# Seven block products in place of eight for the retention's and the merge's products

### What is the reference?

```python
h = rmsnorm(x, norm1_g) * (1.0 + sc1) + sh1                  # (256, 1024)
(..., cq, ck, cv, cg, ga, gb, gc) = split_cols(h @ w_in)      # cq, ck: 1024 columns; cv, cg: 2048; gc: 1024

def retention(q, k, v, g):                                    # 4 heads, 256 wide for q and k, 512 for v
    qr, kr = rot(q), rot(k) * (C_QK_DIM ** -0.5)              # rotary
    o = ((qr @ kr.T) * decay, causal) @ v                     # per head, written here without the chunks
    return silu(g) * rmsnorm(o)

o_c = retention(cq, ck, cv, cg)                               # (256, 2048)
merged = (sigmoid(ga) * (o_a @ w_branch_a) + sigmoid(gb) * (o_b @ w_branch_b)
          + sigmoid(gc) * (o_c @ w_branch_c))                 # w_branch_c: (2048, 1024)
x = x + gt1 * (merged @ w_out)                                # w_out: (1024, 1024)
# then rmsnorm, a router and 32 experts
```

### Which lines change?

Two by two blocks: with A the activations (token tile i, half h of the depth) and B four weight blocks (half of the depth, 512 columns), each pair of column blocks is computed with seven block products and sums of blocks in place of eight block products. `ActSums` holds the four sums of activation blocks, in a ring slot borrowed for the retention (11 slots remain), in the space of v for the output product, in scratch for the merge. `Seven` does the products and the sums of weights, which are made in place in the ring: the first sum by GpSimd, T2 and T4 by VectorE, the last by GpSimd for q, k and the first block of v, and by VectorE for the others. Partial results are copied from PSUM by ScalarE and joined by VectorE. The turned form holds a 128 x 128 weight block and streams 128 tokens. The products converted are q, k, v, g, gate and output of the retention and the merge's. The gate's seven stand beside the heads as 2, 2, 2 and 1. The rotary step now reads q and k from SBUF. The merge's transposes take the quarters in another order, its first block product ahead of the last of them.

```diff
+class ActSums:
+    S3, S1, S2, S4 = range(4)
...
+    def add(self, eng, steps, j):
+        S, A = self.home, self.block
+        out = S[:, j, :, :]
+        if j == self.S3:
+            steps(eng.tensor_tensor(out, A(0, 0), A(1, 0), ALU.subtract))
+        elif j == self.S1:
+            steps(eng.tensor_tensor(out, A(1, 0), A(1, 1), ALU.add))
+        elif j == self.S2:
+            steps(eng.tensor_tensor(out, S[:, self.S1, :, :], A(0, 0), ALU.subtract))
+        else:
+            steps(eng.tensor_tensor(out, A(0, 1), S[:, self.S2, :, :], ALU.subtract))
+        eng.sem_inc(self.net.sem("acts_summed"), 1)
...
+class Seven:
...
+    def quarter(self, pe, bank, units, act, first, last):
+        half = self.kt // 2
+        if self.turned:
+            for m in range(4):
+                out = bank[:, m * P:(m + 1) * P]
+                for k in range(half):
+                    w = self.net.slot(units[k // 4]).rearrange("p (k n) -> p k n", k=4)
+                    mm = pe.matmul(out, w[:, k % 4, m * P:(m + 1) * P], act(k), start=first and m == 0 and k == 0,
+                                   stop=k == half - 1, skip_group_check=True)
+            return mm
+        for k in range(half):
+            w = self.net.slot(units[k // 4]).rearrange("p (k n) -> p k n", k=4)
+            mm = pe.matmul(bank[:, :], act(k), w[:, k % 4, :], start=first and k == 0, stop=k == half - 1,
+                           skip_group_check=True)
+        return mm
...
+    def run(self, pe, name, banks=range(BANKS)):
...
+        if name == "P1":
+            for u in self.B00:
+                net.await_unit(pe, u)
+            self.Y = T.open(pe, (key, "Y"), banks)
+            self.quarter(pe, self.Y, self.B00, self.block(0, 0), True, False).then_inc(parts, 1)
+        elif name == "P7":
+            pe.wait_ge(wide, self.n + 1)
+            act = self.summed(pe, ActSums.S3)
+            self.W = T.open(pe, (key, "W"), banks)
+            self.quarter(pe, self.W, self.B01, act, True, False).then_inc(parts, 1)
+        elif name == "P2":
+            for u in self.B10:
+                net.await_unit(pe, u)
+            pe.wait_ge(snaps, self.count("P1"))
+            T.close((key, "Y"), self.quarter(pe, self.Y, self.B10, self.block(0, 1), False, True))
+        elif name == "P3":
+            for u in self.B11:
+                net.await_unit(pe, u)
+            act = self.summed(pe, ActSums.S4)
+            self.Z = T.open(pe, (key, "Z"), banks)
+            self.quarter(pe, self.Z, self.B11, act, True, False).then_inc(parts, 1)
+        elif name == "P6":
+            pe.wait_ge(down, 2 * self.n + 1)
+            act = self.summed(pe, ActSums.S2)
+            X = T.open(pe, (key, "X"), banks)
+            T.close((key, "X"), self.quarter(pe, X, self.B00, act, True, True))
+            net.release(self.B01, (key, "X"))
+        elif name == "P5":
+            pe.wait_ge(net.sem("last_summed"), self.n + 1)
+            pe.wait_ge(snaps, self.count("P3"))
+            act = self.summed(pe, ActSums.S1)
+            T.close((key, "Z"), self.quarter(pe, self.Z, self.B11, act, False, True))
+            net.release(self.B11, (key, "Z"))
+        elif name == "P4":
+            pe.wait_ge(down, 2 * self.n + 2)
+            pe.wait_ge(snaps, self.count("P7"))
+            T.close((key, "W"), self.quarter(pe, self.W, self.B10, self.block(1, 1), False, True))
+            net.release(self.B00 + self.B10, (key, "W"))
+
+    def run_all(self, pe, names=("P1", "P7", "P2", "P3", "P6", "P5", "P4")):
+        for name in names:
+            self.run(pe, name)
+
+    def first_sum(self, pool):
+        net = self.net
+        for u in self.B01 + self.B11:
+            net.await_unit(pool, u)
+        for a, b in zip(self.B01, self.B11):
+            net.po(pool.tensor_tensor(net.slot(a), net.slot(b), net.slot(a), ALU.subtract))
+        pool.sem_inc(net.sem("pool_summed"), 1)
...
+    def last_sum(self, eng, steps):
+        net = self.net
+        eng.wait_ge(net.sem("weights_summed"), 2 * self.n + 1)
+        eng.wait_ge(net.sem("part_ready"), self.count("P3"))
+        for a, b in zip(self.B11, self.B00):
+            steps(eng.tensor_tensor(net.slot(a), net.slot(a), net.slot(b), ALU.subtract))
+        eng.sem_inc(net.sem("last_summed"), 1)
...
 class Retention(Branch):
+    BESIDE = (("P1", "P7"), ("P2", "P3"), ("P6", "P5"), ("P4",))
...
     def tensor(self, pe):
         net, T = self.net, self.net.T
-        for key in ("ret_q", "ret_k"):
-            for b in range(2):
-                net.product_T(pe, (key, b), net.xT)
-        for b in range(4):
-            net.product(pe, ("ret_v", b), net.xT)
-        for b in range(4):
-            net.product(pe, ("ret_g", b), net.xT)
+        self.lent, self.lender = net.borrow_slot()
+        sums = self.sums = ActSums(net, net.xT, net.ring[:, self.lent * UNIT:(self.lent + 1) * UNIT])
+        for key, dst in (("ret_q", self.qT), ("ret_k", self.kT)):
+            Seven(net, key, sums, [dst[:, 4 * c:4 * c + 4, i * P:(i + 1) * P] for i in range(NT) for c in range(2)],
+                  turned=True).run_all(pe)
...
+        for b in range(2):
+            Seven(net, ("ret_v", b), sums, quarters(self.vv, b)).run_all(pe)
+        for b in range(2):
+            Seven(net, ("ret_g", b), sums, quarters(self.g, b)).run_all(pe)
...
-                self.gate_part(pe, g // 2, g % 2)
+                for name in self.BESIDE[g]:
+                    gate.run(pe, name, high)
...
-        self.tensor_branch(pe, self.catT, kt=16)
+        temps = [self.g[:, 0, c * 512:(c + 1) * 512] for c in range(3)]
+        self.out_sums = ActSums(net, self.catT, self.vv.rearrange("p i d -> p (i d)"), 16)
+        Seven(net, "ret_out", self.out_sums, [None] + temps, 16).run_all(pe)
...
     def gpsimd(self, pool):
         net, sm = self.net, self.small
+        pool.wait_ge(*self.lender)
+        self.sums.add_all(pool, net.po)
+        for n, key in enumerate(("ret_q", "ret_k", ("ret_v", 0), ("ret_v", 1), ("ret_g", 0), ("ret_g", 1),
+                                 ("ret_gate", 0))):
+            net.sevenths[key].first_sum(pool)
+            if n < 3:
+                net.sevenths[key].last_sum(pool, net.po)
         for j in range(8):
...
+        net.sevenths["ret_out"].first_sum(pool)
...
 class Merge(Phase):
+    ORDER = ((0, 0), (0, 1), (1, 1), (1, 0))
...
-        for c in range(2):
-            net.product(pe, ("merge_out", c), self.mT)
+        self.sums = ActSums(net, self.mT, self.sums_home)
+        out = Seven(net, "merge_out", self.sums, self.quarters)
+        for n, (i, c) in enumerate(self.ORDER):
+            if n == 3:
+                pe.wait_ge(self.s("mT_kept"), 1)
+                out.run(pe, "P1")
...
+        pe.wait_ge(self.s("mT_kept"), 3)
+        out.run_all(pe, ("P2", "P7", "P3", "P6", "P5", "P4"))
```

More of the change, by code:

```diff
@@ L169, in __init__ @@
         self.n_norms, self.xT_waits = 0, {}
+        self.n_act_sums, self.n_sevenths = 0, 0
+        self.sevenths = {}
     def sem(self, name):
@@ L213, in return_slots, with borrow_slot, hand_back, next_unit @@
         self.order = list(range(first, SLOTS)) + self.order
+    def borrow_slot(self):
+        s = self.order.pop(0)
+        return s, self.released[self.last[s]]
+    def hand_back(self, s, key):
+        b, k = self.T.jobs[key]
+        self.lent[s] = (self.T.ready[b], k + 1)
+        self.order.append(s)
+    def next_unit(self):
+        u = self.unit
+        self.unit += 1
+        self.place(u)
+        return u
+    def await_unit(self, eng, u):
+        eng.wait_ge(self.slot_loaded(u), 16 * (self.place_of[u][1] + 1))
     def place(self, u, turns=1):
@@ L302, in part, with __init__, block, add_all @@
         return mm
+class ActSums:
+    S3, S1, S2, S4 = range(4)
+    def __init__(self, net, actT, home, kt=KT):
+        self.net, self.actT, self.half = net, actT, kt // 2
+        self.home = home.rearrange("p (s k t) -> p s k t", s=4, k=kt // 2)
+        self.n = net.n_act_sums
+        net.n_act_sums += 1
+    def block(self, i, h):
+        return self.actT[:, h * self.half:(h + 1) * self.half, i * P:(i + 1) * P]
+    def add(self, eng, steps, j):
[10 more added lines that the diff above has]
+        eng.sem_inc(self.net.sem("acts_summed"), 1)
+    def add_all(self, eng, steps):
+        for j in range(4):
+            self.add(eng, steps, j)
+    def wait(self, pe, j):
+        pe.wait_ge(self.net.sem("acts_summed"), 4 * self.n + j + 1)
@@ new lines, with __init__, block, summed @@
+class Seven:
+    def __init__(self, net, key, sums, C, kt=KT, turned=False):
+        self.net, self.key, self.sums, self.C, self.kt, self.turned = net, key, sums, C, kt, turned
+        self.n = net.n_sevenths
+        net.n_sevenths += 1
+        us = [net.next_unit() for _ in range(kt // 2)]
+        q = kt // 8
+        self.B00, self.B10, self.B01, self.B11 = (us[n * q:(n + 1) * q] for n in range(4))
+        net.sevenths[key] = self
```

(246 more changed lines are left out.)

15 lines of the change are left out of this document (8 added, 7 removed).

### What did one profiled run look like?

One profiled execution on the slowest core, in us unless ns is written; L12 is line 12 of the kernel. 1 busy time (PEld: TensorE's weight loads), 2 busy tenths in 40 slices (PEclk: granted clock), 3 DMA queues, 4 the chain that ended last, 5 costly groups with the idle time before them and its releaser, 6 DMA issues.

```text
span 1913.7 us, 22236 instructions
## 1 busy us (share of the span) xinstructions
PE 1777.1 (93%) x7308; PEld 931.3 (49%) x7309; DVE 532.6 (28%) x1226; ACT 376.2 (20%) x690; POOL 171.3 (9%) x376
## 2 busy tenths in 40 slices
PE   7998998999989989999999999999999988898886
PEld 6644333867533348657765484444443323233232
DVE  7834202787430032421573130010140000000002
ACT  3343211223231120141321000111041110110101
POOL 0210221000012200000000000000001110110110
PEclk9899999999989989999999999999999999999998
DMA  9006599474439964324313434331458999999995
GB/s 378 26 1 265 236 420 418 172 292 188 166 114 414 422 268 165 135 99 153 122 54 144 159 149 153 155 132 55 176 199 357 422 422 422 422 422 422 422 422 236
DMA packets 70731, 468.88 MB, mean 245 GB/s; under 512 B 7880, under 2 KB 12656, under 8 KB 15360
## 3 DMA queue, kind: packets, MB, share of 16 engines
q1 hardware_dynamic: 66304, 457.56, 58.9%
q10 hardware_dynamic: 4352, 10.35, 1.5%
HBM read 466.82 MB, written 1.06 MB: 244 GB/s over the span
## 4 chain that ended last, share of the span: by engine, by line
PE 72%; DMA 17%; DVE 6%; ACT 2%; issue 2%; SPq 0%; POOL 0%; ACTq 0%; DVEq 0%; POOLq 0%
PE bank L255 18%; DMA ring_sb<-stream 17%; PE bank L268 14%; PE bank L2866 11%; PE bank L1828 4%; PE bank L2909 4%; PE bank L2876 4%; PE bank L2803 2%; PE bank L301 2%; PE bank L1027 1%; PE bank L2106 1%; PE bank L589 1%; PE bank L1017 1%; PE bank L1463 1%; PE bank L607 0%
## 5 line engine op out<-in xcount | busy, mean ns | idle before, releaser
L2866 PE MATMUL bank<-ring_sb,scratch_sb 128*64 128x512 f32 x1536 | 345.8, 597 | 56.0 <-DMA ring_sb<-stream 49.8
L268 PE MATMUL bank<-xT_sb,ring_sb 128*128 128x256 f32 x1216 | 264.5, 379 | 0.0
L2866 PEld LDWEIGHTS bank<-ring_sb,scratch_sb 128*64 128x64 f32 x1536 | 115.1, 137 | 282.0 <-issue 273.2
L268 PEld LDWEIGHTS bank<-xT_sb,ring_sb 128*128 128x128 f32 x1216 | 230.6, 190 | 33.6 <-issue 2.5
L255 PE MATMUL bank<-ring_sb,xT_sb 128*128 128x512 f32 x416 | 179.4, 592 | 0.0
L255 PE MATMUL bank<-ring_sb,scratch_sb 128*128 128x512 f32 x384 | 170.5, 606 | 7.3 <-ACTq L2470 3.9
L2909 PE MATMUL bank<-ring_sb,scratch_sb 128*64 128x512 f32 x768 | 171.9, 596 | 0.0
L3027 DVE TENSOR_TENSOR scratch_sb<-scratch_sb,bank 128x256 f32<-128x256 f32 (+1 forms) x32 | 17.7, 554 | 407.6 <-PE bank L2866 280.9
L255 PEld LDWEIGHTS bank<-ring_sb,xT_sb 128*128 128x128 f32 x416 | 78.9, 190 | 97.7 <-issue 97.3
L2876 PE MATMUL bank<-scratch_sb 128*128 128x512 f32 x256 | 123.7, 606 | 0.0
L255 PEld LDWEIGHTS bank<-ring_sb,scratch_sb 128*128 128x128 f32 x384 | 74.2, 194 | 100.2 <-issue 92.3
(11 more groups left out here) (412 smaller groups left out, 1588.4 us busy)
## 6 DMA issues: line engine op xcount, KB each, us to landing
ring_sb<-stream SPq DMA_DIRECT2D x432, 1024.0 KB, 11.3
rows_sb<-rows ACTq DMA_DIRECT2D x12, 512.0 KB, 4.7
xT_sb<-xT SPq DMA_DIRECT2D x2, 512.0 KB, 7.4
x_sb<-x SPq DMA_DIRECT2D x1, 1024.0 KB, 19.7
scratch_sb<-bias_by_distance ACTq DMA_DIRECT2D x1, 1024.0 KB, 5.2
out<-x_sb ACTq DMA_DIRECT2D x2, 512.0 KB, 2.6
scratch_sb<-decay ACTq DMA_DIRECT2D x1, 768.0 KB, 5.2
small_sb<-small SPq DMA_DIRECT2D x1, 640.0 KB, 10.8
```

The costliest lines, as they stand in the source:

```text
L268: mm = pe.matmul(t[:, m * SEQ:(m + 1) * SEQ], w[:, k % 4, n0:n0 + P], actT[:, k, :], start=k == 0, stop=k == kt - 1)
L2866: mm = pe.matmul(t[e * TILE:(e + 1) * TILE, :], self.xs[e][:, kk, :], ws[e][:, k, :], start=kk == 0, stop=kk == KT - 1, skip_group_check=True)
```

### How long did it take before?

| what | value |
| --- | --- |
| time, median of 3 runs | 1908.48 us (1907.45 to 1912.69) |
| span of the profiled execution, its own time | 1913.7 us |
| PE busy | 1777.1 us (93%), 7308 instructions |
| PE weight loads busy | 931.3 us (49%) |
| VectorE busy | 532.6 us (28%) |
| ScalarE busy | 376.2 us (20%) |
| GpSimd busy | 171.3 us (9%) |
| mean granted TensorE clock | 0.975 of full speed |
| HBM read | 466.82 MB, 244 GB/s over the span |

### Faster or slower?

The kernel now needs 1.2% less time.

The changed kernel took 1887.1 us (median of 4 runs, 1885.0 to 1891.1), the kernel before beside it 1910.6 us (1907.5 to 1914.5). The ratio is 0.9875 with a 95% interval of 0.9853 to 0.9898, about 23.5 us less. A second comparison, beside the experiments, gave 1891.5 against 1911.3 us, 0.9894 (0.9869 to 0.9919).

What follows compares the result with a forecast made beforehand. TensorE was taken to bound the retention and the merge; savings of 29 us less some 7 us for stalls and sums left 24 us, so 1884 us was forecast, range 1874 to 1897 us.

Steps and rivals of the forecast that it cites:

- The main step: Retention and merge: TensorE streams seven quarters of a block product in place of eight, each quarter worth 3.43 us.
- v and g: Two blocks of v and two of g: 4 x 3.43 = 13.7 us gained, about 1.5 us stall in the first v.
- q and k: Turned queries and keys: 26.9 us stand for 27.7 us each, with about 1.5 us of stall in each.
- The size of a record: In turned q and k: 0.12 us for a record of 128 columns, 0.217 us for one of 256.
- The gate and the copies behind it: Tail from the last attention matmul to the output product: 3.43 us less gate, copies no longer queue, about 4 us gained.
- The output product: Product of twice the depth: one eighth of 58.0 us, about 6.9 us gained, about 2 us back for late sums.
- The merge: Merge: 3.43 us, and its first quarter covers part of 3.2 us before its product; about 4.5 us gained.
- The 2 us for GpSimd's two late sums: Output product: GpSimd must make two sums of 2048 after a late weight block, costing about 2 us.
- The way to slower: GpSimd's sums take twice as long, every quarter waits some 0.5 us: over 35 us lost, 1920 us; slower 0.04.

### Why was the prediction right, and which terms were not?

**The main step, streaming time of the missing product, held.** In the kernel before, TensorE streamed almost without a gap through this part, so one block product less in eight (four matmuls, eight records) was expected to come off the end at 3.43 us each. The change made the kernel 23.5 us faster (1910.6 to 1887.1 us), and the changed part, from q to the last transposes behind the merge, takes 284.98 us in place of 308.65. With the eighth block product put back and everything else of the change kept, the part took 312.30 us and the kernel 1920.2 us beside 1911.3 of the kernel before: the gain is the missing product, worth 27.3 us here, less 3.7 us that the scheme costs.

**v and g were expected to give 13.7 less 1.5 us, and gave 9.6.** TensorE waited 2.2 us for GpSimd's last weight sum in the first v, close to the 1.5 us forecast. What was not priced is the granted clock behind that wait: 0.63 and 0.51 over the next 4 us, the lower of its two levels (1.2 of 2.4 GHz) for most of it, 1.7 us lost.

**q and k were expected to lose about 1.4 us, and gave 2.0.** The two waits, 2.7 us together, were as forecast (two of 1.5). The size of a record was wrong: 0.112 us for 128 columns in a long run of them, not the 0.12 us read from a burst of 32 records behind a pause.

**The gate and the copies behind it were expected to give about 4 us, and gave 4.06.** The last part of the gate is one block product (3.43 us) in place of two, and the copies start earlier.

**The output product was expected to give 6.9 less 2 us, and gave 8.2.** The sum itself was off: one eighth of 58.0 us is 7.25. 6.9 us is the eighth of the 55.1 us left without the 2.9 us that the lower clock cost the kernel before at the start of this product; the changed kernel lost only 1.5 us there, and 6.9 and 1.4 make about the 8.2. The 2 us for GpSimd's two late sums did not show as a wait, but by luck: the second sum ended 8.1 us after the output product had begun, and the first block product, which needs no sum, lasted that long only at the lower clock. With the last weight sum of q, k and the first v on VectorE the clock stayed at 1.00 here, TensorE waited 1.2 us for the same two sums, and the output product took 49.8 us again. So 1.2 to 1.5 of the 2 us are there, as wait or hidden behind the lower clock.

**The merge was expected to give 4.5 us, and gave none (+0.2).** The forecast ended at TensorE's last matmul, and there it was right: the six block products behind the transposes end at about 1346.85 + 20.84 = 1367.7 us, 26.6 us after the output product, where the kernel before took 31.3. But three of the four quarters of the result are then joined by VectorE in steps of 0.7 us, from 1364.4 us until the next transposes at 1376.4; in the kernel before only 3.8 us lay between the last product and those. From the end of the output product to those transposes 35.33 us pass, 35.16 before. With one more block product between the last two of the merge it stayed at 35.34 us; with one more ahead of the second last, on which VectorE's joining waits, it grew to 38.77. With the merge alone put back to eight products the kernel took 1887.4 us beside 1891.5, no longer than with seven.

**The way to slower did not come, though half of its mechanism did.** It needed GpSimd and VectorE to slow each other and every block product to wait. They do hold each other up (below), but in q, k, v and g the block products follow one another without a wait, apart from the three for GpSimd's last sum: a later block of g runs at 0.429 us a record, the rate of the plain product.

**That the total came out so close is luck.** The misses, 2.6 and 4.7 us against the forecast, and 3.4 and 3.3 us for it, cancel: 24 us forecast, 23.7 us in the changed part.

**GpSimd's late sum is not mended by moving it.** With that sum for q, k and the first v on VectorE the kernel took 1897.2 us against 1891.5: the wait in q went, but in k and v the sum then stood behind the rotary steps in VectorE's queue, and TensorE waited 4.7 and 5.6 us in place of 1.6 and 2.2, with 2.4 us more lost to the lower clock in k.

### What carries over to other kernels?

Where TensorE streams without a gap in float32 and the other engines idle, as here, one product less in eight is worth its streaming time less what the scheme costs (27.3 less 3.7 us here), and every sum of blocks that is not ready at its product's turn takes some of it back; the count of products, the waits at the sums and the clock behind them give the time. Follow such a change beyond the last matmul: the joining of the partial products is a serial tail on VectorE, and a product at the end of a stage gains only what that tail leaves. Before a sum is moved between engines, read what already stands in the other's queue at that moment.

### What was not expected of the hardware?

VectorE and GpSimd held each other up on sums and products of two operands in SBUF. The timeline of the changed kernel in the first v (start, duration, operation, idle before):

```profile
1158.61 5.37 POOL L490 TENSOR_TENSOR ring_sb<-ring_sb 128x2048 f32<-128x2048 f32 x1 [16.65 <-PE bank L394]
1159.77 4.76 DVE L2741 TENSOR_TENSOR scratch_sb<-scratch_sb 128x512 f32<-128x512 f32 x1
...
1164.23 4.67 POOL L467 TENSOR_TENSOR ring_sb<-ring_sb 128x2048 f32<-128x2048 f32 x1 [0.24 <-POOL ring_sb L490]
1164.57 4.88 DVE L2742 TENSOR_TENSOR scratch_sb<-scratch_sb 128x512 f32<-128x512 f32 x1
```

The two rotary multiplications of 512, 0.69 us when alone, last 4.76 and 4.88 us and end 0.5 us after GpSimd's sum. GpSimd's own sum, 4.5 us in q, lasts 5.4 us where VectorE was still in one when it began. A VectorE addition with one operand in a PSUM bank (L514 in q) took its 0.69 us from 1110.96 us on, in the midst of a sum of GpSimd that ran from 1110.62 to 1115.31. The Trainium skill, "SBUF — State Buffer", section "SBUF: two separate sides", says that the two engines share a pair of ports under an exclusive lock, held for a whole instruction, also by a VectorE operation with two SBUF inputs; these rows agree.

The Trainium skill, "GPSIMD Engine Reference", section "3.1 Elementwise — side-by-side cycle accounting", gives 2293 ns for VectorE and 4497 ns for GpSimd for a float32 sum of 2048; the trace agrees for VectorE (2292 ns), and for GpSimd in q (4.51 us), where VectorE was in no sum when it began; elsewhere it has up to 5.4 us.

The length of a wait alone did not tell whether the granted clock fell behind it. Behind the wait of 2.2 us in the first v it was 0.63 and 0.51, behind 1.2 and 1.6 us in q and k 1.00. But with the merge put back to eight products, pauses of 0.44 and 1.19 us ahead of its products were followed by 0.57 over 4 us, and in the kernel before the same two pauses (0.43 and 1.20 us) by 1.00. And behind the same pause of 2.99 us ahead of the output product the changed kernel had 0.60, and the one with the last weight sum on VectorE 1.00. What decides between them stays open.
